# First stages of a streaming encoder step: v's slabs outside the ring, v's LayerNorm on unscaled products, the bias as a row of the mix, shared banks for the output products

### Which function is being tuned?

```python
h = rmsnorm(x, norm_mix[0])                       # D = 1024
a_val, a_gate, u, v = split(h @ w_in, 4)          # 512 columns each
a = a_val * sigmoid(a_gate)
a_conv = causal_dwconv(a, past_a, conv_w)         # 31 taps
a_out = silu(layernorm(a_conv + conv_b, lna_g, lna_b))
v = layernorm(v, lnv_g, lnv_b)                    # v is an output too
s = einsum("gij,bnjgd->bnigd", masked(ws), v) + bs
x = x + concat([a_out, u * s]) @ w_out
# then in both layers the ConvFFN, and a short convolution mixer in the second
x = x + (silu(dwconv3(g)) * up) @ w_down          # g, up = split(rmsnorm(x) @ w_up)
```

### Which lines change?

- v's four slabs leave the ring for a buffer of their own ("late"), which the low halves of the weights and the float16 hidden rows take over later. The first slab is requested behind all parts of x; the second part of the constants is requested after the squares. The warm-up grows from 10 to 16 products.
- v's input is no longer scaled by its row's reciprocal root. The mean square joins the variance instead: it is added, times EPS, to the variance plus the square of EPS. VectorE first adds v's eight squares to two, so that TensorE takes 4 one-column calls where it took 16. ScalarE does the gain where GpSimd did.
- The mix bias becomes row 97 of the mix weights against a row of ones. The gating product u * s is made on VectorE straight from PSUM, where VectorE added the bias and GpSimd multiplied.
- outb and outa of the same output tile accumulate in one region of a bank; three, three, one and one tiles share a bank. The eight additions of outb to x go. outa's first three tiles are interleaved by k.
- The scaling of A's LayerNorm reads the spread rows in PSUM, without a copy to r_rows.
- GpSimd takes 45 tap additions where it took 41, VectorE four taps less.
- The two halves of the activation in the highs lie one behind the other without a gap, and bg is computed from column 2 where it began at 4.

```diff
-WARM_UP = 10
+WARM_UP = 16
-POOL_TAPS = [(1, 0, TAPS), (3, 17, TAPS)]
+POOL_TAPS = [(1, 0, TAPS), (3, 13, TAPS)]
+OUT_GROUPS = (range(0, 3), range(3, 6), range(6, 7), range(7, 8))
+def base(*key):
+    return NORM_AT[2] if key[0] == "bg" else begin(*key)
...
+        late = sbuf("late", max(4 * SLAB, halves // 2))
+        hidden16 = late[:, 0:FF * T // 2].bitcast(F16).rearrange("p (j n) -> p j n", j=FF)
+        w_lo = late[:, FF * T // 2:halves // 2].bitcast(F16).rearrange("p (i n) -> p i n", i=SPLIT_DEPTH)
+        def high_part(both, k, first):
+            return both[:, k, 0:T - first]
+        def low_part(both, k, first):
+            return both[:, k, T - first:2 * (T - first)]
...
@@ SyncE
             for h in range(X_PARTS):
                 sp.dma_start(x[:, h * tiles:(h + 1) * tiles, :], x_in[h]).then_inc(x_loaded[h], 16)
-                if h == 0:
-                    sp.dma_start(ring[:, 0:SLAB], slabs[0]).then_inc(load[0], 16)
-            for n in range(1, N_SLABS):
+            for n in range(N_SLABS):
...
+                if n in V_SLABS:
+                    i = n - V_SLABS.start
+                    sp.dma_start(v_slab(i), slabs[n]).then_inc(v_load[i], 16)
+                    continue
...
@@ TensorE
-                                            both[:, k, :, o:T], start=k == 0, stop=k == ks - 1)
+                                            both[:, k, 0:2 * (T - o)], start=k == 0, stop=k == ks - 1)
...
+            def out_tiles(key, rhs, tiles):
+                m = key[1]
+                if key[0] == "outb" and tiles[0] == 0:
+                    bank_free(key)
+                for k in tiles:
+                    slab_ready(FIRST_TILE[key] + k)
+                    last = nc.tensor.matmul(out_sum(m), tile(FIRST_TILE[key] + k), rhs(k),
+                                            start=key[0] == "outb" and k == 0 and m == out_group(m)[0],
+                                            stop=key[0] == "outa" and k == 3, skip_group_check=True)
...
-                if c == 1:
-                    spread("rms0")
+                if c == 0:
+                    stat("rms0", ones, [square[:, i, 0:A_COLS] for i in range(2)], lambda i: pe.wait_ge(sum_ready, 1))
                 product(("gate", c), with_history, A_COLS)
                 if c == 0:
-                    rms(0, slice(0, A_COLS))
-                elif c == 1:
-                    stat("rms_v", ones, [square[:, k, VCOLS] for k in range(KD)],
-                         lambda k: pe.wait_ge(sq_v_ready, 1))
-                elif c == 2:
-                    spread("rms_v")
-            pe.wait_ge(hv_ready, 1)
+                    spread("rms0")
+            pe.wait_ge(sum_v_ready, 1)
+            pe.wait_ge(r_ready, 1)
+            for b in range(2):
+                for i in range(2):
+                    at = A_COLS + b * V_BLOCK
+                    last = nc.tensor.matmul(psum[0:V_BLOCK, STAT_BANK, V_STAT + b:V_STAT + b + 1],
+                                            square[:, i, at:at + V_BLOCK], ones[:, 0:1], start=i == 0, stop=i == 1)
+            last.then_inc(v_stat_done, 1)
...
-                            pe.wait_ge(v_ready, b + 1)
+                            pe.wait_ge(evacuated, emptied("v", b))
+                        rows = V_BLOCK + 1 - b
                         last = nc.tensor.matmul(psum[64 * h:64 * h + 64, bank("mix", c), 0:T],
-                                                v_rows[0:V_BLOCK, b, 64 * g:64 * g + 64], mix_w[0:V_BLOCK, b, g, :],
+                                                v_rows[0:rows, b, 64 * g:64 * g + 64], mix_w[0:rows, b, g, :],
...
+            for k in range(4):
+                pe.wait_ge(evacuated, emptied("mix", k))
+                out_tiles(("outb", 0), lambda k: gated[:, k, :], range(k, k + 1))
             for m in range(KD):
-                product(("outb", m), lambda k: s_bias[:, k, :], T,
-                        (lambda k: pe.wait_ge(b_out, k + 1)) if m == 0 else None)
+                if m:
+                    out_tiles(("outb", m), lambda k: gated[:, k, :], range(4))
...
-            for m in range(KD):
-                product(("outa", m), lambda k: a_gate[:, k, 0:T], T,
-                        (lambda k: pe.wait_ge(a_out, k + 1)) if m == 0 else None)
+            for k in range(4):
+                pe.wait_ge(a_out, k + 1)
+                for m in OUT_GROUPS[0]:
+                    out_tiles(("outa", m), lambda k: a_gate[:, k, 0:T], range(k, k + 1))
+            for m in range(OUT_GROUPS[0].stop, KD):
+                out_tiles(("outa", m), lambda k: a_gate[:, k, 0:T], range(4))
...
@@ ScalarE
+            def gain_v(first, end):
+                for k in range(first, end):
+                    nc.scalar.activation(hv[:, k, :], hv[:, k, :], ACT.Identity,
+                                         scale=cst("gain", k)).then_inc(hv_gained, 1)
...
@@ VectorE
+            def v_sums():
+                dve.wait_ge(sq_v_ready, 1)
+                n = step(dve.tensor_tensor(square[:, 0:4, VCOLS], square[:, 0:4, VCOLS], square[:, 4:8, VCOLS], ALU.add))
+                dve.wait_ge(dve_step, n)
+                dve.tensor_tensor(square[:, 0:2, VCOLS], square[:, 0:2, VCOLS], square[:, 2:4, VCOLS],
+                                  ALU.add).then_inc(sum_v_ready, 1)
...
+            def mix_tile(c):
+                out = read("mix", c)
+                dve.wait_ge(evacuated, emptied("u", c))
+                dve.tensor_tensor(gated[:, c, :], out[:, 0:T], u[:, c, :], ALU.mult).then_inc(evacuated, 1)
...
+            dve.wait_ge(tap_summed, 1)
+            centre()
+            mean_square("var")
+            split_low(first_lows[0])
+            dve.wait_ge(r_spread, STAT["var"] + 1)
             for c in range(4):
-                out = read("mix", c)
-                dve.tensor_tensor(s_bias[:, c, :], out[:, 0:T], bs[:, c, :], ALU.add).then_inc(evacuated, 1)
...
+                dve.tensor_tensor(conv0[:, c, :], conv0[:, c, :], psum[:, STAT_BANK, 0:A_COLS],
+                                  ALU.mult).then_inc(a_scaled, 1)
```

More of the change, by code:

```diff
@@ L119, with turn @@
 FIRST_TILE, SLAB_USED, N_SLABS = _places()
+V_SLABS = range(FIRST_TILE["v", 0] // 8, FIRST_TILE["v", 0] // 8 + 4)
+def turn(n):
+    return n if n < V_SLABS.start else n - len(V_SLABS)
+RING_SLABS = [n for n in range(N_SLABS) if n not in V_SLABS]
 SPLIT_KINDS = ("up", "down", "hx", "bg")
@@ L167, with _banks @@
 DVE_TAPS = (TAPS, 0, TAPS, POOL_TAPS[1][1])
-ACT_ADDS = (0, 0, 5, 14, len(TAP_ADDS))
-POOL_ADDS = (0, 0, 2, 9, 22, 30, len(TAP_ADDS))
-STATS = ["rms0", "rms_v", "var", "rms1", "rms2", "rms3", "rms4"]
+ACT_ADDS = (0, 0, 4, 13, len(TAP_ADDS))
+POOL_ADDS = (0, 0, 3, 10, 22, 37, len(TAP_ADDS))
+STATS = ["rms0", "var", "rms1", "rms2", "rms3", "rms4"]
 STAT = {name: n for n, name in enumerate(STATS)}
-STAT_BLOCKS = {"rms0": (2, A_COLS // 2), "rms_v": (2, V_BLOCK), "var": (2, A_COLS // 2)}
+STAT_BLOCKS = {"rms0": (2, A_COLS // 2), "var": (2, A_COLS // 2)}
 for _name in ("rms1", "rms2", "rms3", "rms4"):
     STAT_BLOCKS[_name] = (2, (T - NORM_AT[int(_name[-1])]) // 2)
-WARM_UP = 10
+WARM_UP = 16
+V_STAT = 510
 Y_PARTS = (0, 3, 6, KD)
-_READS = np.cumsum([2 if key[0] == "g" else 1 for key in ORDER])
+_READS = np.cumsum([{"g": 2, "outb": 0}.get(key[0], 1) for key in ORDER])
+def _banks():
+    home, tenant, freed = {}, {}, {}
+    first_out, first_ffn = GROUP["outb", 0], GROUP["g", 0, 0]
+    for n, key in enumerate(ORDER):
+        if key[0] in ("outb", "outa"):
+            at = next(b for b, group in enumerate(OUT_GROUPS) if key[1] in group)
+        else:
+            at = (n if n < first_out else n - first_ffn + len(OUT_GROUPS)) % BANKS
+        home[key] = at
+        before = tenant.get(at)
+        if before and not (key[0] in ("outb", "outa") and before[0] in ("outb", "outa")):
+            freed[key] = before
+        tenant[at] = key
+    return home, freed
+BANK_OF, TENANT_BEFORE = _banks()
 def begin(*key):
@@ L221, with build @@
 LOWS_USED = _lows_used()
-def build(nc, x_in, xv_in, slabs, consts_in, mix_in, bs_in, lnv_in, y_out, a_state, c_state, f_state, v_out):
+def build(nc, x_in, xv_in, slabs, consts_in, mix_in, lnv_in, y_out, a_state, c_state, f_state, v_out):
     with ExitStack() as ctx:
@@ L307, in bank, with out_group, out_sum, v_slab @@
         def bank(*key):
-            return GROUP[key] % BANKS
+            return BANK_OF[key]
+        def out_group(m):
+            return next(group for group in OUT_GROUPS if m in group)
+        def out_sum(m):
+            at = (m - out_group(m)[0]) * T
+            return psum[:, BANK_OF["outa", m], at:at + T]
         def tile(t):
-            at = (t // 8) % RING * SLAB + t % 8 * P
+            at = turn(t // 8) % RING * SLAB + t % 8 * P
             return ring[:, at:at + P]
         def slab(n):
-            return ring[:, n % RING * SLAB:(n % RING + 1) * SLAB]
+            at = turn(n) % RING * SLAB
+            return ring[:, at:at + SLAB]
+        def v_slab(i):
```

(129 more changed lines are left out.)

173 lines of the change are left out of this document (56 added, 117 removed).

### What did one profiled run look like?

One profiled execution on the slowest core, in us unless ns is written; L12 is line 12 of the kernel. 1 busy time (PEld: TensorE's weight loads), 2 busy tenths in 40 slices (PEclk: granted clock), 3 DMA queues, 4 the chain that ended last, 5 costly groups with the idle time before them and its releaser, 6 DMA issues.

```text
span 369.5 us, 8964 instructions; the slowest of 8 cores (361.7 to 369.5 us)
## 1 busy us (share of the span) xinstructions
PE 350.0 (95%) x3138; PEld 332.8 (90%) x3138; DVE 286.9 (78%) x749; ACT 214.1 (58%) x480; POOL 161.6 (44%) x352
## 2 busy tenths in 40 slices
PE   5999998999999999999999999999999999999970
PEld 5999377889999999999999999999999999989970
DVE  0386988484998988989995888574998899889941
ACT  2342761874666566579884553293666656688810
POOL 1174996073763233251423554273764334431110
PEclk9878999999999999999999999999999999999995
DMA  7999999997999999999999999899999999997006
GB/s 168 327 302 338 304 306 312 192 287 216 290 315 305 301 305 310 307 306 327 345 323 333 296 323 318 285 276 327 310 319 320 296 324 318 317 326 245 3 0 59
DMA packets 30956, 103.27 MB, mean 279 GB/s; under 512 B 4576, under 2 KB 6240, under 8 KB 30816
## 3 DMA queue, kind: packets, MB, share of 16 engines
q1 hardware_dynamic: 28608, 100.49, 87.4%
q10 hardware_dynamic: 2304, 2.22, 3.1%
HBM read 101.85 MB, written 0.84 MB: 278 GB/s over the span
## 4 chain that ended last, share of the span: by engine, by line
PE 68%; DVE 9%; issue 7%; POOL 6%; ACT 4%; DMA 2%; POOLq 0%; SPq 0%; DVEq 0%; ACTq 0%
PE psum L431 37%; PE psum L447 20%; PE psum L461 10%; DVE w_lo L1246 6%; DMA x_all<-x_in 2%; POOL conv L901 2%; POOL sumsq L951 2%; PE psum L497 2%; ACT tap L688 1%; POOL tap_sum L901 1%; DVE x_all L1291 1%; POOL a_in L912 1%; DVE x L1215 1%; ACT w_hi L731 1%; ACT a_gate L748 0%
## 5 line engine op out<-in xcount | busy, mean ns | idle before, releaser
L431 PE MATMUL psum<-xg,ring 128*128 128x138 f32 (+3 forms) x1024 | 140.4, 292 | 3.2 <-DMA ring<-slabs 2.1
L431 PEld LDWEIGHTS psum<-xg,ring 128*128 128x128 f32 x1024 | 130.6, 195 | 4.9 <-DMA ring<-slabs 2.3
L1246 DVE SCALAR_TENSOR_TENSOR w_lo<-ring,w_hi 128x1024 f16<-128x1024 f32 x104 | 129.9, 1267 | 0.0
L731 ACT ACTIVATE w_hi<-ring 128x1024 fp32r<-128x1024 f32 x104 | 106.1, 1046 | 0.0
L447 PE MATMUL psum<-x_split,w_hi 128*128 128x272 f32 (+1 forms) x480 | 76.2, 299 | 0.4 <-POOL x_split L960 0.4
L447 PEld LDWEIGHTS psum<-x_split,w_hi 128*128 128x128 f32 x480 | 63.9, 188 | 0.7 <-POOL x_split L960 0.6
L966 POOL TENSOR_TENSOR result<-silu,factor 128x104 f32<-128x104 f32 (+1 forms) x44 | 19.2, 436 | 79.4 <-ACT silu L823 71.8
L447 PE MATMUL psum<-hidden,w_hi 128*128 128x272 f32 (+1 forms) x352 | 51.0, 295 | 0.0
L447 PEld LDWEIGHTS psum<-hidden,w_hi 128*128 128x128 f32 x352 | 45.8, 189 | 0.0
L767 ACT ACTIVATE conv_out<-conv_in,const 128x136 f32<-128x136 f32 (+1 forms) x52 | 20.9, 401 | 31.4 <-DVE conv_in L1194 30.4
L461 PE MATMUL psum<-x,w_lo 128*128 128x136 f16 (+1 forms) x480 | 39.1, 223 | 0.0
(11 more groups left out here) (116 smaller groups left out, 429.0 us busy)
## 6 DMA issues: line engine op xcount, KB each, us to landing
ring<-slabs SPq DMA_DIRECT2D x188, 512.0 KB, 7.7
mix_w<-mix ACTq DMA_DIRECT2D x1, 828.0 KB, 13.7
hv<-xv_in SPq DMA_DIRECT2D x1, 768.0 KB, 12.4
x_all<-x_in SPq DMA_DIRECT2D x4, 168.0 KB, 7.9
ln_v_rows<-lnv ACTq DMA_DIRECT2D x1, 384.0 KB, 9.7
bias_s<-bs ACTq DMA_DIRECT2D x1, 276.0 KB, 14.9
const<-consts ACTq DMA_DIRECT2D x1, 258.0 KB, 7.4
y<-xg SPq DMA_DIRECT2D x1, 201.0 KB, 5.9
```

The costliest lines, as they stand in the source:

```text
L431: last = nc.tensor.matmul(psum[:, bank(*key), 0:n], tile(FIRST_TILE[key] + k), rhs(k), start=k == 0, stop=k == ks - 1)
L731: nc.scalar.activation(w_hi[:, s % SPLIT_DEPTH, :], slab(n), ACT.Copy, scale=W_SCALE).then_inc(w_hi_ready, 1)
L1246: dve.scalar_tensor_tensor(w_lo[:, i, :], slab(SPLIT_SLABS[s]), W_SCALE, w_hi[:, i, :].bitcast(F32), ALU.mult, ALU.subtract).then_inc(w_lo ...
```

### What were the times without the change?

| | before |
|---|---|
| measured time, median of 3 runs | 372.48 us (372.35 to 373.01) |
| profiled execution, its own time / span | 371.8 us / 369.5 us |
| PE / DVE / ACT / POOL busy | 350.0 / 286.9 / 214.1 / 161.6 us |
| spans of the eight cores | 361.7 us (core 3) to 369.5 us (core 7) |
| mean granted TensorE clock of the cores | 0.974 (core 7) to 0.991 (core 3) |

### What did the forecast say?

TensorE, busy in 95% of the span, was taken as the bound; savings of 2.4, 0.15, 2.8, 0.9 and 0.3 less costs of 1, 0.2 and 0.4 gave 4.95 us, 367.5 us; likeliest 366.5 us, range 362.3 to 370.5.

### What happened to the run time?

New time over old: 1.0856, so slower.

| | before | after |
|---|---|---|
| measured time, median of 5 runs | 372.48 us (371.81 to 387.2) | 404.0 us (403.42 to 407.15) |
| profiled execution / span of its slowest core | 371.8 / 369.5 us (core 7) | 407.15 / 404.8 us (core 5) |
| PE / DVE / ACT / POOL busy | 350.0 / 286.9 / 214.1 / 161.6 us | 349.5 / 281.5 / 216.9 / 162.3 us |
| mean granted clock of the cores | 0.974 to 0.991 | 0.931 to 0.945 |

The changed kernel is slower: the ratio is 1.0856, with a 95% interval of 1.0827 to 1.0886. TensorE's busy time is the same to 0.5 us, so on balance the added time is time in which TensorE stands idle.

The account below looks back on a forecast made before the run.

Parts of the forecast that it names:

- wider halves of bg: In bg's computation: the wider halves were to cost 0.2 us.
- strongest way to the slower side: GpSimd's four further taps and VectorE's queue delay mean and centring some 5 us, clock still falls: 374.5 us; slower 0.05.
- The one-column products and the clock: v's mean square: 8 instructions instead of 32 save 2.4 us; matmuls behind gain 2.8 us as the clock holds.
- The longer warm-up: Ahead of 14 us: may spare some cores a clock fall; no term in the sum, likeliest time 366.5 after 367.5 us.
- the closer halves: Activation halves read as one row may help a little; no term of their own in the sum.
- The waits for the gating product and for a_gate: Gating wait of 1.2 us becomes about 0.3 us at the last mix bank, saving 0.9; a_gate waits, 0.3 us, go.
- The first slab: At the start: slab 0 lands behind all of x, about 1 us later, with six more warm-up products in the gap.
- The norm behind outa: Behind outa: starts from a group of three tiles, 0.4 us later; GpSimd's split already ends last there.

### Why was the prediction wrong?

The prediction was 366.5 us; the kernel took 404.0 us, from 372.48 us.

**The main cause.** The change makes the mix bias a 97th partition of the mix weights and loads all 97 with one request. TensorE then stood still for 37.4 us in front of the mix products, which began 57.8 us after the request. 97 is prime, and once the other transfers had stopped, the load ran at 25 GB/s with a DMA share of 0.07, about one engine of sixteen, where this kernel moves 330 GB/s from 20 to 40 us. The Trainium skill, "DMA: Bandwidth & Descriptors", section "Why a DMA increments its semaphore by 16 and not by 1", states that such a request uses the largest number of engines up to 16 that divides its outermost sizes, and lists 127 partitions with 1 engine and 96 with 16; by that rule 97 gives 1, and the traces agree. The runs show it: with the load cut into 96 partitions and 1, the 96 landed in 10.0 us, the wait vanished, and the kernel took 385.94 us beside 389.19 us of the kernel before on the same chip; with 98 partitions in one request it took 386.95 us. The kernel before with nothing but a 97th row of zeros took 412.76 us beside the same 389.19 us, and with 98 rows, on another chip, 386.57 us beside 387.94 us. The late request is not the cause: the load cut in two was asked for just as late (29.7 us) and the mix still started at 51.0 us. Asking for the 97 partitions 12.7 us earlier didn't cure it either: the kernel took 405.65 us, as another load that v's rows need then landed 60.5 us after its request.

**The step that failed.** The prediction's sum had as added costs a later first slab, wider halves of bg and a later norm, and its strongest way to the slower side was VectorE's and GpSimd's queue in front of the mean. The load of the mix had no term at all. It was in the diff, as one more row in a request, and the prediction put it at nothing without a reason. The runs show 37.4 us of waiting in its place, of which the 6.6 us gained ahead of the mix hide a part, so that the mix began 30.8 us later than in the kernel before. Some 3.8 us came on top, because the clock had fallen to its lower level of 1.2 GHz in the idle time: the mix took 4.00 us instead of 2.15 and the first output product 4.05 us instead of the 2.15 us of the run with two requests.

**The one-column products and the clock: right in size, the cause argued.** The prediction cut v's mean square from 32 one-column instructions to 8 and expected 2.4 us from that and 2.8 us more from a clock that no longer falls behind them. The mean square shrank from 3.16 us to 0.76 us. In the changed kernel the granted clock is 1.00 on all eight cores from 20 to 40 us, and the 32 matmuls that took 7.8 us before are now part of 96 that take 13.88 us, 4.6 us for each 32: 3.2 us. But that the one-column products made the clock fall is not shown, and three things speak against them alone. The longer warm-up came with the same change. In the kernel before with 98 rows, cores 1, 3 and 5 kept 1.00 from 20 to 35 us with all 32 of these products. And with only 8 of them, in the run with two early requests, core 6 fell to 0.50 behind a wait of 2.17 us for a slab.

**The longer warm-up: more than was allowed for.** The prediction had no term for it in the sum and took 1 us off for it and for the closer halves together. Between 8 and 14 us, six of the eight cores of the kernel before fell to 0.74 or below, and none of the changed kernel. On the slowest core of each profile, the first 32 matmuls of val and gate took 6.9 us before and 4.8 us after, without the mean square between them: 2.1 us. One core of the mended kernel with 98 partitions fell there all the same, so the longer warm-up as the cause is argued, too.

**The waits for the gating product and for a_gate: right, and larger.** The prediction expected 0.9 us from making the gating product on VectorE and 0.3 us from the interleaved output products. Both waits, 1.2 and 0.3 us, left the list. With two requests the first output product starts 2.1 us after the mix instead of 3.4 us, and outa takes 7.5 us instead of 8.8 us from its first product to the next stage: 1.3 us each.

**The first slab: right, and small.** Requested behind all of x, it was to cost about 1 us. TensorE began at 9.51 us instead of 8.40 us, 1.1 us.

**The norm behind outa: right in kind, too small.** The prediction let it start 0.4 us later and had GpSimd's split end last. From the first gate product of the ConvFFN to the second, 5.8 us passed on each of the eight cores of the kernel before. In the three profiles with a mended load it is 6.9 to 10.0 us on 24 cores, 1.1 to 4.2 us more. The longest wait in it, 1.34 us on the quickest core, is for a tile that ScalarE gains; GpSimd's split adds 0.48 us. So time that outa gains is waited for here. On 15 of the 24 cores the clock was also low in the second gate product, which took 3.6 to 4.0 us instead of 2.13.

**The feared queues on VectorE and GpSimd: did not happen.** The prediction's way to a slower kernel was that GpSimd's four further taps and VectorE's queue hold up the mean of the convolution by some 5 us. In the run with two requests TensorE starts that mean at 55.1 us with no wait in front of it, 8.2 us ahead of the kernel before.

**What was left of the gain.** With the load mended, cores of undisturbed clock are 3.7 to 5.4 us quicker than those of the kernel before: 360.05 us (two requests) and 359.2 us (98 partitions) against 364.6 us, and, on another chip, 361.05 us (two early requests) against 364.75 us. The sum of the prediction had 4.95 us. That it lies inside is in part luck: more was gained ahead of the mix than the sum had, and more was lost at the norm. The whole kernel, by its slowest core, took 385.94 us beside 389.19 us, less than 1% less. The one mended run whose eight cores all kept their clock took 366.99 us. The single row that the prediction overlooked outweighed all of this about eightfold.

### What carries over to other kernels?

Look at the outermost size of every load that a change touches: 96 partitions landed in 10.0 us and 98 made no one wait, while 97 ran at the rate of one DMA engine of sixteen. A further row goes into a request of its own, or the count is padded to one with a large divisor. When a load is slow, look at what stands behind it as well: the next requests of the same engine, and everybody's traffic on the shared DMA engines.

### What did the runs show of the hardware that I had not expected?

- One DMA engine, by the share of 0.07, moved 23 to 25 GB/s, and a load on it delays others. The Trainium skill, "DMA: Bandwidth & Descriptors", section "Queues, rings and completion order", says that SyncE's and ScalarE's queues have their rings on the same 16 engines. The trace agrees: while the load of 97 partitions ran, slabs asked for by SyncE took 43.8 us to land, against 7.8 us over the run.
- A request behind such a load holds the engine that issues it. In the kernel before with a 97th row, ScalarE's next request took 21.90 us to issue, against 0.36 us with 98 rows, and ScalarE computed nothing meanwhile. In the changed kernel the second store of a_state took 17.01 us to issue, at a time when TensorE and VectorE stood still for the mix weights anyway.
- In the experiments some cores held a granted clock of 0.81, between the two levels, for over 100 us. Core 4 of the run with two requests issued 162 recorded matmuls from 140 to 160 us at 0.81, where core 7 of the same run issued 193 at 1.00; their spans were 382.4 and 360.6 us. In the profiled runs these were always whole pairs of cores: 0 to 5 with two requests, and 2, 3, 6 and 7 in the kernel before with 98 rows. The kernel before had cores at a mean of 0.90 to 0.92 in each of its 20 runs there, with times of 385.57 us and more. Why it falls on these cores is open; no run was made for it.
